# Keys and heads turned by a transposing DMA from pass 8 on, the first state product behind the first numerators, merge work in another order (hybrid RG-LRU and mLSTM block, 8 cores)

## The chip, the cores and the metric

The kernel runs on the 8 cores of one Trainium2 chip. The batch of 16 sequences is cut over the cores, two sequences of 2048 tokens each, and the cores exchange nothing. The metric is device time in microseconds of the slowest core, and every comparison is with the kernel before on the same chip.

## What is computed

The block reads `x` (tokens by 1024 channels), normalises it, projects it to 7176 columns, runs two token mixers on it, merges them and projects back. What matters here is the second mixer, four heads of 256 channels, in chunks of 128 tokens, and the merge:

```python
    c = jax.nn.silu(causal_dwconv(m_x, ml_conv_w, ml_conv_b))
    q = heads(headwise(c, ml_w_q))
    k = heads(headwise(c, ml_w_k)) * (1.0 / math.sqrt(DH_M))
    v = heads(headwise(m_x, ml_w_v))
    ...
        num = jnp.einsum("bhjs,bhse->bhje", s_qk, v_) + \
            e_inter[..., None] * jnp.einsum("bhjd,bhde->bhje", q_, C)
    ...
        C_new = decay[..., None, None] * C + jnp.einsum("bhs,bhsd,bhse->bhde", wg, k_, v_)
    ...
    h_m = (h_m - mu) * lax.rsqrt(var + EPS) * ml_norm_g.astype(jnp.float32).reshape(H_M, DH_M)
    h_m = h_m.reshape(B, S, D_M) + ml_skip.astype(jnp.float32) * c.astype(jnp.float32)
    y_m = (h_m * jax.nn.silu(m_z.astype(jnp.float32))).astype(dt)

    y = jax.nn.sigmoid(gate_r) * jnp.einsum("bsr,rd->bsd", y_r, w_branch_r) + \
        jax.nn.sigmoid(gate_m) * jnp.einsum("bsm,md->bsd", y_m, w_branch_m)
    out = jnp.einsum("bsd,de->bse", y, w_out)
    return x + rms_norm(out, g_post)
```

## The kernel before, in words

A core walks through 8 tiles of 512 tokens (tiles 0 to 3 are its first sequence, 4 to 7 its second). A tile has four passes, one for each pair of 128-channel blocks of the first mixer and one head of the second. There are 32 passes; pass P belongs to tile t = P // 4 and head h = P % 4. The activations lie with channels on the partitions.

Within a pass the second mixer needs two changes of layout. **The keys**: the products with the state need the convolved input `cbf` (channels by tokens) with tokens on the partitions. `keys` lets TensorE transpose its eight 128x128 blocks into a PSUM bank (line 420), and ScalarE copies the bank to `cb` (line 779). **The heads**: the normalised outputs `hn` (tokens by channels, written by `heads_scale` on ScalarE, line 753) must go back to channels by tokens. `heads_back` lets TensorE transpose eight blocks into a bank (line 428), and VectorE's `heads_out` reads that bank (lines 1103 and 1113) and writes `ymT`, the input of one half of the merge.

A head's four chunks of 128 tokens go through three steps on TensorE: the scores (line 459), the state product of keys and values (line 468, PSUM banks 6 and 7, which VectorE's `state` empties into `Cst`, line 1064), and the numerators (lines 479 and 483), which VectorE's `step_b` reads (lines 1071, 1073, 1076). The second part of the numerators needs `Cbf`, the state scaled by ScalarE (line 796).

The merge and the output projection of tile t-1 are spread over the passes of tile t. A pass has 11 gaps between its own parts, numbered 0 to 10. The 32 merge items of a tile are `gr` and `gm` (gates: eight matmuls with `xnT`, line 490, then a tanh on ScalarE, line 808) and `br` and `bm` (branches: eight matmuls with `yrT` or `ymT`, line 504, then one instruction on VectorE, lines 1123 and 1125). They take one gap each in passes h = 0, 1 and 2; after a `bm`, GpSimd adds the two products into `yT` (line 1381). The eight half output blocks `o` (line 514) take gaps of the pass with h = 3, with squares on ScalarE (line 816), a small chain for the root on GpSimd (lines 1387 to 1392) and two steps on VectorE (lines 1144 and 1153).

The order of each engine is written out by hand: all five engines have a loop over P that calls the same parts, and semaphores tie them together. All PSUM results but the state product take six banks in rotation (`fill` in the tensor part): a new result waits until the one that took the same bank six fills earlier has been read. Weights come through two rings of eight slots, `ringH` for the passes and `ringG` for merge and output. From the second use of a row on, SyncE loads it from a bf16 copy in device memory: a load is issued when the use eight places earlier has ended. SyncE's instructions also wait in order, so whatever waits there holds the loads behind it.

At the head of a pass come, on TensorE, the values (line 401), the queries (line 412, which need both casts of `cbf` by GpSimd, line 1353), the key transposes, gap 0, in some passes a block of transposed `x` (line 343), the head transposes of the pass before, and the gate products of the first mixer (lines 437 and 439) around gap 1.

## Time and profile before

| | |
|---|---|
| median of 3 runs | 1539.37 us (1538.21 to 1541.38) |
| profiled execution, own time | 1538.17 us |
| its span (slowest core, core 1) | 1536.4 us |
| spans of the 8 cores | 1530.2 to 1536.4 us |
| mean granted TensorE clock, by core | 0.987 to 0.990 |
| TensorE busy | 1434.8 us, 93% |
| ScalarE, VectorE, GpSimd busy | 66%, 65%, 27% |
| busy share of the DMA engines by the two main queues | 47.6% and 10.8% |

A row of the timeline gives the start, the duration, the engine, the line, the operation with its tiles, how many like instructions it merges, and in brackets how long the engine had been idle before it and what ended that. Matmuls overlap: the time that one row takes from TensorE is read from its start to the start of the row behind it, not from its duration. The time of a device run holds some 2 us beside the span of its slowest core.

### The profile page before, as it was taken

Reading aid. Unit: us, or ns where it says so; the run is one execution under the profiler, and the core shown is the slowest. Engines: PE = TensorE matmul, PEld = TensorE weight load, DVE = VectorE, ACT = ScalarE, POOL = GpSimd, SP = SyncE. Lnnn points to the kernel's source line nnn. Section 1 sums busy time; section 2 is a strip of 40 time slices with the busy share of each in tenths; the row PEclk is TensorE's granted clock in tenths of the full one; section 3 lists DMA queues with packets and bytes.
Section 4 is the critical chain, followed back from the end, with each engine's and each line's share of the span. In section 5 each row is a group of like instructions: output and inputs, shape, how many; then the busy total and the mean of one; then the engine's idle time right before and its main releaser. Section 6 shows DMA issues by size and latency. Waiting matters only on the chain.

```text
span 1536.4 us, 24786 instructions; the slowest of 8 cores (1530.2 to 1536.4 us)
## 1 busy us (share of the span) xinstructions
PE 1434.8 (93%) x8192; PEld 761.4 (50%) x8192; DVE 997.8 (65%) x1851; ACT 1019.1 (66%) x1687; POOL 412.0 (27%) x765
## 2 busy tenths in 40 slices
PE   4878899999999999999999999999999999999897
PEld 2444455554555555555555445555455555555443
DVE  2665866577665876667766686658766576666623
ACT  4776777676677767767776667767677776656512
POOL 4532333323212222212322221222322123222112
PEclk9898999999999999999999999999999999999999
DMA  9976699875744365452853537444664436445374
GB/s 185 202 174 133 115 244 236 182 183 166 220 141 133 124 198 152 131 152 90 240 151 105 171 114 216 144 131 124 182 182 131 138 111 192 117 131 164 103 207 130
DMA packets 119502, 243.60 MB, mean 159 GB/s; under 512 B 13264, under 2 KB 13776, under 8 KB 119376
## 3 DMA queue, kind: packets, MB, share of 16 engines
q1 hardware_dynamic: 106608, 218.87, 47.6%
q0 software_dynamic: 12768, 23.15, 10.8%
q8 instruction: 67, 1.10, 0.3%
q14 instruction: 59, 0.48, 0.1%
HBM read 227.36 MB, written 37.75 MB: 173 GB/s over the span
## 4 chain that ended last, share of the span: by engine, by line
PE 71%; DVE 10%; ACT 8%; POOL 5%; issue 4%; DMA 2%; DVEq 0%; POOLq 0%; SPq 0%; ACTq 0%
PE ps L335 22%; PE ps L490 13%; PE ps L504 13%; PE ps L449 6%; PE ps L514 4%; DVE s_u L1000 3%; PE ps L391 2%; PE ps L468 1%; POOL s_cbf L1353 1%; PE ps L483 1%; POOL s_rs L1373 1%; ACT s_sqj L816 1%; PE ps L412 1%; PE ps L356 1%; ACT s_hn L753 1%
## 5 line engine op out<-in xcount | busy, mean ns | idle before, releaser
L335 PE MATMUL ps<-s_xnT,s_ringH 128*128 128x512 bf16 x2048 | 473.2, 379 | 1.3 <-DVE s_to_ L1071 1.3
L335 PEld LDWEIGHTS ps<-s_xnT,s_ringH 128*128 128x128 bf16 x2048 | 198.1, 98 | 221.2 <-DVE s_to_ L1071 3.9
L490 PE MATMUL ps<-s_xnT,s_ringG 128*128 128x512 bf16 x1024 | 243.3, 381 | 12.1 <-DVE s_xnT L936 10.0
L1381 POOL TENSOR_TENSOR s_yT<-s_ty 128x512 bf16<-128x512 f32 x64 | 83.8, 1309 | 339.7 <-DVE s_ty L1125 339.7
L808 ACT ACTIVATE s_trm<-ps 128x512 f32<-128x512 f32 x128 | 76.7, 599 | 134.5 <-PE ps L490 134.5
L490 PEld LDWEIGHTS ps<-s_xnT,s_ringG 128*128 128x128 bf16 x1024 | 98.8, 98 | 120.8 <-DVE s_xnT L936 11.0
L1000 DVE SCALAR_TENSOR_TENSOR s_u<-s_rxf,s_pv,s_u 128x512 f32<-128x512 f32 x192 | 147.8, 770 | 4.5
L1347 POOL CAST s_ubf<-s_u 128x512 bf16<-128x512 f32 x64 | 39.4, 616 | 347.4 <-DVE s_u L1000 347.4
L740 ACT ACTIVATE s_szm<-ps 128x512 f32<-128x512 f32 x64 | 38.2, 597 | 137.2 <-PE ps L335 137.2
L449 PE MATMUL ps<-s_ringH,s_xnT 128*128 128x256 bf16 x1024 | 125.5, 277 | 0.0
L514 PE MATMUL ps<-s_ringG,s_yT 128*128 128x512 bf16 x512 | 118.9, 382 | 4.1 <-DVE s_ty L1144 2.6
L504 PE MATMUL ps<-s_ymT,s_ringG 128*128 128x512 bf16 x512 | 121.1, 379 | 0.2 <-DVE s_ymT L1113 0.2
L504 PE MATMUL ps<-s_yrT,s_ringG 128*128 128x512 bf16 x512 | 121.3, 380 | 0.0
L449 PEld LDWEIGHTS ps<-s_ringH,s_xnT 128*128 128x128 bf16 x1024 | 101.1, 99 | 14.1 <-issue 0.3
L1064 DVE SCALAR_TENSOR_TENSOR s_Cst<-s_Cst,s_gcol,ps 128x514 f32<-128x514 f32 x112 | 83.2, 743 | 25.1 <-ACT s_Cbf L796 24.7
L1125 DVE SCALAR_TENSOR_TENSOR s_ty<-s_trm,ps 128x512 f32<-128x512 f32 x64 | 44.0, 687 | 84.8 <-PE ps L504 84.7
L1123 DVE SCALAR_TENSOR_TENSOR s_ty<-s_trm,ps 128x512 f32<-128x512 f32 x64 | 44.0, 687 | 82.7 <-PE ps L504 75.6
L796 ACT ACTIVATE s_Cbf<-s_Cst,s_gcol 128x514 bf16<-128x514 f32 x120 | 87.1, 726 | 1.7 <-DVE s_Cst L1059 1.4
L735 ACT ACTIVATE ps<-ps 128x512 f32<-128x512 f32 x64 | 37.3, 582 | 73.2 <-PE ps L335 72.9
L1071 DVE SCALAR_TENSOR_TENSOR s_to_<-s_to_,ps 128x257 f32<-128x257 f32 x128 | 53.5, 418 | 49.6 <-PE ps L483 43.3
L514 PEld LDWEIGHTS ps<-s_ringG,s_yT 128*128 128x128 bf16 x512 | 49.8, 98 | 59.2 <-DVE s_ty L1144 3.0
L504 PEld LDWEIGHTS ps<-s_ymT,s_ringG 128*128 128x128 bf16 x512 | 49.8, 98 | 56.5 <-DVE s_ymT L1113 0.8
(142 smaller groups left out, 2559.9 us busy)
## 6 DMA issues: line engine op xcount, KB each, us to landing
s_ringH<-wbf SPq DMA_DIRECT2D x280, 256.0 KB, 2.8
s_ringG<-wbf SPq DMA_DIRECT2D x280, 256.0 KB, 2.8
s_xt<-x SPq DMA_DIRECT2D x64, 512.0 KB, 5.7
out<-s_xt SPq DMA_DIRECT2D x32, 512.0 KB, 3.6
s_ringH<-wbig POOLq DMA_DIRECT2D x40, 256.0 KB, 6.3
wbf<-s_ringH SPq DMA_DIRECT2D x40, 256.0 KB, 5.9
s_ringG<-wbig POOLq DMA_DIRECT2D x40, 256.0 KB, 8.9
wbf<-s_ringG SPq DMA_DIRECT2D x40, 256.0 KB, 8.5
```

The source lines that it names most:

```text
L335: i = E.do(e.matmul(bank(b), ringH[:, s, k, :], xnT[:, tb, k, :], start=k == 0, stop=k == KC - 1))
L449: i = E.do(e.matmul(bank(b)[:, s2 * 256:(s2 + 1) * 256].rearrange("p (a c) -> p a c", a=2), xnT[:, tb, k, t0:t0 + 128], ringH[:, s:s + 2, ...
L490: i = E.do(e.matmul(bank(b), ringG[:, s, k, :], xnT[:, it[1] % 3, k, :], start=k == 0, stop=k == KC - 1))
L504: i = E.do(e.matmul(bank(b), ringG[:, s, k, :], y[:, t % 2, k, :], start=k == 0, stop=k == KC - 1))
L514: i = E.do(e.matmul(bank(b).rearrange("p (a c) -> p a c", a=4), yT[:, k, sub * 128:(sub + 1) * 128], ringG[:, s - 3:s + 1, k, :], start=k ...
L796: E.do(e.activation(Cbf[:, sub % 2, :, 0:257], Cst[:, h, :, 0:257], AF.Copy, scale=gcol[:, t % 2, 32 + sub * 4 + h:33 + sub * 4 + h])).the ...
L808: E.do(e.activation(trm[:, g, :], bank(b), AF.Tanh, scale=0.5)).then_inc(emptied[b], 1)
L1000: E.do(e.scalar_tensor_tensor(u32[:, p2, :], rxf[:, p2, jj:jj + T], pv[:, PV_RCW + jj, c:c + 1], u32[:, p2, :], ALU.mult, ALU.add)).then_i ...
L1064: E.do(e.scalar_tensor_tensor(Cst[:, h, :, 0:257], Cst[:, h, :, 0:257], gcol[:, t % 2, 32 + sub * 4 + h:33 + sub * 4 + h], dc, ALU.mult, A ...
L1071: E.do(e.scalar_tensor_tensor(to_[:, sub, 0:257], to_[:, sub, 0:257], 1.0, bank(b)[:, 128:385], ALU.add, ALU.mult)).then_inc(emptied[b], 1)
L1123: E.do(e.scalar_tensor_tensor(t1m, trm[:, 0, :], 1.0, bank(b), ALU.add, ALU.mult)).then_inc(emptied[b], 1)
L1381: E.do(e.tensor_tensor(yT[:, j, :], t1m, y2, ALU.add)).then_inc(sem("y_up"), 1)
```

## The change

From pass 8 on the keys, and from pass 8 to pass 30 the heads, are transposed by a DMA that SyncE issues, from SBUF to SBUF: `keys_turn` at the head of the pass, `heads_turn` after gap 1 of the next pass. TensorE's transposes, their PSUM banks and ScalarE's copy of the keys are left out there. `heads_scale` moves on ScalarE from the head of the pass behind the copies of values and queries and the state read; `heads_out` moves on VectorE from before gap 1 to behind gap 2. From pass 4 on the first state product of a pass stands behind the first numerators, on TensorE and on VectorE. In the merge each `gr` but the first stands ahead of the `bm` of the block before it. The last half output block moves from gap 9 to gap 10. With heads by DMA, VectorE does the second convolution `r_conv(Q, 1)` before `heads_shift`. Some loads of `x` rows are issued one or two gaps sooner.

```diff
+TURN = 8
...
-GAPS_OUT = (2, 3, 5, 6, 7, 8, 9, 9)
+GAPS_OUT = (2, 3, 5, 6, 7, 8, 9, 10)
...
+def merge_order(t):
+
+    order = [("gr", t, 0), ("br", t, 0), ("gm", t, 0)]
+    for j in range(7):
+        order += [("gr", t, j + 1), ("bm", t, j), ("br", t, j + 1), ("gm", t, j + 1)]
+    return order + [("bm", t, 7)]
...
+    cb = sb("cb", [128, 2, NSUB, 128], BF16)
...
+    hT = sb("hT", [128, NSUB, 2, 128], BF16)
...
-        for (dh, g), it in zip(GAPS_MERGE, [(k, t - 1, j) for j in range(8) for k in ("gr", "br", "gm", "bm")]):
+        for (dh, g), it in zip(GAPS_MERGE, merge_order(t - 1)):
...
+    def keys_by_dma(P):
+        return P >= TURN
+
+    def heads_by_dma(P):
+        return TURN <= P < NP - 1
...
         def keys(P):
+            if keys_by_dma(P):
+                return
...
         def heads_back(P):
+            if heads_by_dma(P):
+                return
...
+        def outer(P, sub):
             if not closes(P, sub):
-                for key in (("ct", P), ("v", P, sub // 2)):
-                    vb, vn = table.of[key]
+                vb, vn = table.of[("v", P, sub // 2)]
+                E.wait_ge(emptied[vb], vn)
+                if keys_by_dma(P):
+                    E.wait_ge(sem("c_turned"), 16 * (P - TURN + 1))
+                else:
+                    vb, vn = table.of[("ct", P)]
                     E.wait_ge(emptied[vb], vn)
                 E.wait_ge(sem("wva_col"), P + 1)
                 b = fill(("dc", P, sub), BDC)
                 for kc in range(2):
-                    i = E.do(e.matmul(ps[:, BDC + kc, 0:257], cb[:, sub, kc * 128:(kc + 1) * 128], wva[:, sub, 0:257], start=True, stop=True))
+                    i = E.do(e.matmul(ps[:, BDC + kc, 0:257], cb[:, kc, sub, :], wva[:, sub, 0:257], start=True, stop=True))
                 i.then_inc(full[b], 1)
...
+            if P < 4:
+                outer(P, 0)
+            if P > 0:
                 out_gates(P, 0)
             gap(P, 2)
             step_b(P, 0)
+            if P >= 4:
+                outer(P, 0)
             gap(P, 3)
             step_a(P, 1)
+            outer(P, 1)
...
         def heads_scale(P):
             E.wait_ge(sem("nmr_up"), P + 1)
             if P > 0:
-                look(E, ("ht", P - 1))
+                if heads_by_dma(P - 1):
+                    E.wait_ge(sem("h_turned"), 16 * (P - TURN))
+                else:
+                    look(E, ("ht", P - 1))
...
+                if sub == 0 and hf == 0 and t + 2 < NT:
+                    look(E, ("x", t + 2, NSUB - 1))
                 E.flush()
-                e.activation(sqj[:], bank(b), AF.Square, accum_out=ss2[:, sub % 2, hf:hf + 1]).then_inc(sem("o_sq"), 1)
+                e.activation(xs[:, 0:T], bank(b), AF.Square, accum_out=ss2[:, sub % 2, hf:hf + 1]).then_inc(sem("o_sq"), 1)
...
             if P > 0:
-                heads_scale(P - 1)
+                if not heads_by_dma(P - 1):
+                    heads_scale(P - 1)
                 values(P)
             else:
                 out_gates(0, 0)
             queries(P)
             keys(P)
             state_read(P, 0)
+            if heads_by_dma(P - 1):
+                heads_scale(P - 1)
             gap(P, 0)
             rg_tanh(P, 0)
...
         def heads_out(P):
             t, h = P // 4, P % 4
-            b = look(E, ("ht", P))
+            if heads_by_dma(P):
+                E.wait_ge(sem("h_turned"), 16 * (P - TURN + 1))
+            else:
+                b = look(E, ("ht", P))
             for e2 in range(2):
                 c = 2 * h + e2
                 E.wait_ge(sem("scm_up"), 2 * P + e2 + 1)
-                i = E.do(e.scalar_tensor_tensor(c32[:, P % 2, e2, :], bank_bf(b)[:, e2 * 512:(e2 + 1) * 512], pv[:, PV_MNG, c:c + 1], c32[:, P % 2, e2, :], ALU.mult, ALU.add))
-                i.then_inc(emptied[b] if e2 == 1 else sem("m_t1"), 1)
+                if heads_by_dma(P):
+                    c4 = c32[:, P % 2, e2, :].rearrange("p (s c) -> p s c", s=NSUB)
+                    i = E.do(e.scalar_tensor_tensor(c4, hT[:, :, e2, :], pv[:, PV_MNG, c:c + 1], c4, ALU.mult, ALU.add))
+                    i.then_inc(sem("h_read") if e2 == 1 else sem("m_t1"), 1)
...
-            if P > 0:
+            if P > 0 and not heads_by_dma(P - 1):
...
             step_a(P, 0)
-            state(P, 0)
+            if P < 4:
+                state(P, 0)
             rg_input(P, 1)
             gap(P, 2)
             if more and h == 3:
                 gate_peaks(t + 1)
             step_b(P, 0)
+            if P >= 4:
+                state(P, 0)
+            if heads_by_dma(P - 1):
+                heads_out(P - 1)
...
-                out_scale(t - 1, 3)
+                out_scale(t - 1, 3, (0,))
+            if Q < NP and heads_by_dma(P):
+                r_conv(Q, 1)
             heads_shift(P)
             gap(P, 10)
-            if Q < NP:
+            if Q < NP and not heads_by_dma(P):
                 r_conv(Q, 1)
             if outs:
+                out_scale(t - 1, 3, (1,))
                 out_sum(t - 1, 2)
                 out_sum(t - 1, 3)
...
+        def keys_turn(P):
+            E.wait_ge(sem("cbf_up"), 2 * P + 2)
+            look(E, ("pv", P - 1, 3))
+            E.do(e.dma_start_transpose(out=cb[:].rearrange("p k s c -> p (k s) c"), in_=cbf[:].rearrange("p k c -> p (k c)"))).then_inc(sem("c_turned"), 16)
+
+        def heads_turn(P):
+            E.wait_ge(sem("hn_up"), 4 * P + 4)
+            if P > TURN:
+                E.wait_ge(sem("h_read"), P - TURN)
+            E.do(e.dma_start_transpose(out=hT[:].rearrange("p s e c -> p (s e) c"), in_=hn[:].rearrange("p s c -> p (s c)"))).then_inc(sem("h_turned"), 16)
...
+            if keys_by_dma(P):
+                keys_turn(P)
...
+            if heads_by_dma(P - 1):
+                heads_turn(P - 1)
...
+            if h == 2 and t > 0:
+                rows_in(("r", t - 1, 2))
             if prev:
                 rows_out(t - 1, 1)
...
+            if h == 2 and t > 0:
+                rows_in(("r", t - 1, 3))
+            if h == 3:
+                rows_in(("x", t + 2, 0))```

What the diff does to the order of the instructions is shown at three places. First GpSimd at the end of pass 11 (h = 3), where `s_ms` and the second `s_rs` belong to the last half output block and `s_cbf` are the casts that the queries of pass 12 need. Before:

```order
L1373 TENSOR_TENSOR s_rs<-s_epsv,s_neghalf 128x4
L1387 TENSOR_TENSOR s_ms<-s_ss 128x1
L1389 TENSOR_SCALAR s_ms<-s_ms 128x1
L1392 TENSOR_TENSOR s_rs<-s_ms,s_neghalf 128x1
L1353 CAST s_cbf<-s_c 128x512 x2
L1362 MEMSET s_to_ 128x4
L1366 CAST s_wva<-s_gcol 128x4
L1347 CAST s_ubf<-s_u 128x512
```

and after:

```order
L1429 TENSOR_TENSOR s_rs<-s_epsv,s_neghalf 128x4
L1409 CAST s_cbf<-s_c 128x512 x2
L1418 MEMSET s_to_ 128x4
L1422 CAST s_wva<-s_gcol 128x4
L1403 CAST s_ubf<-s_u 128x512
L1443 TENSOR_TENSOR s_ms<-s_ss 128x1
L1445 TENSOR_SCALAR s_ms<-s_ms 128x1
L1448 TENSOR_TENSOR s_rs<-s_ms,s_neghalf 128x1
```

The three instructions of the output block have gone behind both casts of `cbf` and behind the cast of `ubf`. The second place is TensorE at the head of pass 12 (h = 0), from the queries to the item of gap 3. Before:

```order
L412 MATMUL ps<-s_cbf,s_wM 128x512 x4
L420 MATMUL ps<-s_ident,s_cbf 128x128 x8
L490 MATMUL ps<-s_xnT,s_ringG 128x512 x8
L428 MATMUL ps<-s_ident,s_hn 128x128 x8
...
L459 MATMUL ps<-s_qT,s_cbf 128x128 x2
L468 MATMUL ps<-s_wva,s_cb 128x257 x2
L449 MATMUL ps<-s_ringH,s_xnT 128x256 x16
L490 MATMUL ps<-s_xnT,s_ringG 128x512 x8
L479 MATMUL ps<-s_wva,s_smT 128x257
L483 MATMUL ps<-s_Cbf,s_qT 128x257 x2
L504 MATMUL ps<-s_ymT,s_ringG 128x512 x8
```

and after:

```order
L427 MATMUL ps<-s_cbf,s_wM 128x512 x4
L515 MATMUL ps<-s_xnT,s_ringG 128x512 x8
...
L478 MATMUL ps<-s_qT,s_cbf 128x128 x2
L468 MATMUL ps<-s_ringH,s_xnT 128x256 x16
L515 MATMUL ps<-s_xnT,s_ringG 128x512 x8
L504 MATMUL ps<-s_wva,s_smT 128x257
L508 MATMUL ps<-s_Cbf,s_qT 128x257 x2
L493 MATMUL ps<-s_wva,s_cb 128x257 x2
L515 MATMUL ps<-s_xnT,s_ringG 128x512 x8
```

Both rows of eight transposes are gone, the state product (`s_wva,s_cb`) has moved behind the numerators, and gap 3 holds a gate item where a `bm` stood. The third place is VectorE in pass 11 (h = 3), where `s_gl` is the scan of the gate peaks for the next tile. Before:

```order
L1103 SCALAR_TENSOR_TENSOR s_c<-ps,s_pv,s_c 128x512 x2
L1113 TENSOR_TENSOR s_ymT<-s_c,s_szm 128x512 x2
L1006 SCALAR_TENSOR_TENSOR s_u<-s_ti,s_u 128x512
L1047 TENSOR_TENSOR s_smT<-ps,s_maskT 128x128
L1064 SCALAR_TENSOR_TENSOR s_Cst<-s_Cst,s_gcol,ps 128x2x257
L1006 SCALAR_TENSOR_TENSOR s_u<-s_ti,s_u 128x512
L963 SCALAR_TENSOR_TENSOR s_gl<-s_gA,s_Gext 4x512
L1071 SCALAR_TENSOR_TENSOR s_to_<-s_to_,ps 128x257
L1073 BN_STATS s_stats<-s_to_ 128x6
L1076 BN_AGGR s_mv<-s_stats 128x2
L1047 TENSOR_TENSOR s_smT<-ps,s_maskT 128x128
```

and after:

```order
L1046 SCALAR_TENSOR_TENSOR s_u<-s_ti,s_u 128x512
L1087 TENSOR_TENSOR s_smT<-ps,s_maskT 128x128
L1046 SCALAR_TENSOR_TENSOR s_u<-s_ti,s_u 128x512
L1003 SCALAR_TENSOR_TENSOR s_gl<-s_gA,s_Gext 4x512
L1111 SCALAR_TENSOR_TENSOR s_to_<-s_to_,ps 128x257
L1113 BN_STATS s_stats<-s_to_ 128x6
L1116 BN_AGGR s_mv<-s_stats 128x2
L1104 SCALAR_TENSOR_TENSOR s_Cst<-s_Cst,s_gcol,ps 128x2x257
L1148 SCALAR_TENSOR_TENSOR s_c<-s_hT,s_pv,s_c 128x512 x2
L1163 TENSOR_TENSOR s_ymT<-s_c,s_szm 128x512 x2
L1087 TENSOR_TENSOR s_smT<-ps,s_maskT 128x128
```

The state update and the four instructions of `heads_out` now stand between the first chunk's statistics and the second chunk's mask (`s_smT`), which the second numerators need.

## Rows read from the trace of the kernel before

**Rows 1.** Section 1 of the page: engine, busy us, share, instructions
```profile
PE 1434.8 (93%) x8192; PEld 761.4 (50%) x8192; DVE 997.8 (65%) x1851; ACT 1019.1 (66%) x1687; POOL 412.0 (27%) x765
```

**Rows 2.** Timeline, TensorE, every idle stretch from pass 14 to pass 16
```profile
652.03 1.90 PE L490 MATMUL ps<-s_xnT,s_ringG 128*128 128x512 bf16 x8 [1.66 <-DVE s_xnT L936]
...
697.37 0.39 PE L439 MATMUL ps<-s_ubf,s_wx 128*128 128x512 bf16 x1 [0.22 <-ACT s_wva L764]
698.16 0.38 PE L437 MATMUL ps<-s_ubf,s_wa 128*128 128x512 bf16 x1 [0.40 <-POOL s_ubf L1347]
699.26 0.28 PE L459 MATMUL ps<-s_qT,s_cbf 128*128 128x128 bf16 x2 [0.51 <-ACT s_cb L779]
...
707.66 0.40 PE L483 MATMUL ps<-s_Cbf,s_qT 128*128 128x257 bf16 x2 [0.15 <-ACT s_Cbf L796]
716.87 1.90 PE L514 MATMUL ps<-s_ringG,s_yT 128*128 128x512 bf16 x8 [0.52 <-DVE s_ty L1144]
740.21 1.02 PE L412 MATMUL ps<-s_cbf,s_wM 128*128 128x512 bf16 x4 [1.87 <-POOL s_cbf L1353]
```

**Rows 3.** Timeline, TensorE at the head of pass 16
```profile
741.07 0.61 PE L420 MATMUL ps<-s_ident,s_cbf 128*128 128x128 bf16 x8
741.51 1.89 PE L490 MATMUL ps<-s_xnT,s_ringG 128*128 128x512 bf16 x8
743.24 0.61 PE L428 MATMUL ps<-s_ident,s_hn 128*128 128x128 bf16 x8
```

**Rows 4.** Section 6 of the page: issues, KB each, median us from issue to landing
```profile
s_ringG<-wbf SPq DMA_DIRECT2D x280, 256.0 KB, 2.8
```

**Rows 5.** Timeline, GpSimd at the end of pass 15
```profile
734.52 1.01 POOL L1373 TENSOR_TENSOR s_rs<-s_epsv,s_neghalf 128x4 f32<-128x4 f32 x1 [0.87 <-DVE s_epsv L1090]
...
737.61 2.45 POOL L1353 CAST s_cbf<-s_c 128x512 bf16<-128x512 f32 x2
```

**Rows 6.** Timeline, the last block of x before pass 14
```profile
647.58 0.61 PE L343 MATMUL ps<-s_ident,s_xs 128*128 128x128 bf16 x8
...
648.52 2.32 DVE L1000 SCALAR_TENSOR_TENSOR s_u<-s_rxf,s_pv,s_u 128x512 f32<-128x512 f32 x3
...
650.76 1.22 DVE L936 TENSOR_TENSOR s_xnT<-ps,s_pv 128x1024 bf16<-128x1024 bf16 x1
```

**Rows 7.** Timeline, first numerators of pass 20 and what VectorE makes of them
```profile
929.08 0.74 DVE L1064 SCALAR_TENSOR_TENSOR s_Cst<-s_Cst,s_gcol,ps 128x514 f32<-128x514 f32 x1
...
931.61 1.89 PE L504 MATMUL ps<-s_ymT,s_ringG 128*128 128x512 bf16 x8
...
931.95 0.42 DVE L1071 SCALAR_TENSOR_TENSOR s_to_<-s_to_,ps 128x257 f32<-128x257 f32 x1 [1.52 <-PE ps L483]
...
932.94 0.18 DVE L1076 BATCH_NORM_AGGREGATE s_mv<-s_stats 128x2 f32<-128x6 f32 x1
```

**Rows 8.** Timeline, ScalarE at the head of pass 16
```profile
737.99 2.06 ACT L753 ACTIVATE s_hn<-s_to_,s_nmr,s_rs 128x256 bf16<-128x256 f32 x4
...
739.96 1.54 ACT L764 ACTIVATE s_wva<-ps,s_gcol 128x256 bf16<-128x256 f32 x4
...
741.38 1.09 ACT L773 ACTIVATE s_qT<-ps 128x512 bf16<-128x512 f32 x2
```

**Rows 9.** Timeline, TensorE and VectorE in pass 15, and heads_out in pass 16
```profile
694.14 1.04 PE L401 MATMUL ps<-s_wv,s_mxb 128*128 128x256 bf16 x8
...
703.45 1.27 DVE L963 TENSOR_TENSOR_SCAN s_gl<-s_gA,s_Gext 4x512 f32<-4x512 f32 x1
...
704.65 0.39 DVE L1071 SCALAR_TENSOR_TENSOR s_to_<-s_to_,ps 128x257 f32<-128x257 f32 x1
...
743.96 1.41 DVE L1103 SCALAR_TENSOR_TENSOR s_c<-ps,s_pv,s_c 128x512 f32<-128x512 bf16 x2 [2.82 <-PE ps L428]
...
745.28 1.28 DVE L1113 TENSOR_TENSOR s_ymT<-s_c,s_szm 128x512 bf16<-128x512 f32 x2
```

**Rows 10.** Timeline, TensorE in the last merge
```profile
1470.69 3.22 PE L490 MATMUL ps<-s_xnT,s_ringG 128*128 128x512 bf16 x8 [2.03 <-DMA s_ringG<-wbf]
```

59 lines of the change are left out of this document (28 added, 31 removed).

## The prediction

> **What bounds the kernel now.** Three views, in this order. The first section of the page has TensorE busy for 1434.8 of 1536.4 us, with ScalarE and VectorE near two thirds [rows 1], so the first question is where TensorE's 101.6 idle microseconds are. The second view is TensorE's timeline with its idle stretches. From pass 8 on it is dense: a tile has seven waits and they add up to 5.3 us [rows 2]. They are one of 1.66 us for the last block of x, three of together 1.13 us at the head of the pass with h = 3, two of 0.15 and 0.52 us inside that pass, and one of 1.87 us for the casts of `cbf` at its end. The third view is the other engines' timeline around each wait, to see what is late next once TensorE does less. The reader is to see that a transposed block saves its whole time only where nobody else is late, and in the pass with h = 3 ScalarE and VectorE are.
>
> **TensorE's transposes.** Eight of them take 0.44 us from start to start, 741.07 to 741.51 [rows 3]; the head transposes have the same duration in the same group. The keys go in 24 passes and the heads in 23, which is 10.8 and 10.1 us. Outside h = 3 there are 18 key blocks and 17 head blocks, at 0.45 and 0.44: 15.6 us. The 6 passes with h = 3 are costed below, as a whole.
>
> **The casts of `cbf`.** GpSimd starts the root for the heads at 734.52, is done at 735.53, and starts the casts only at 737.61 [rows 5]; between lie the three small instructions of the last half output block. They now stand behind. TensorE reaches the queries 1.73 us later too, as that block (an item takes 1.73 us, 741.51 to 743.24 [rows 3]) now stands between convolution and values. The casts end two microseconds sooner, at about 738.0; even with the 2.45 us that two casts can take [rows 5] that is ahead of the queries. The wait of 1.87 us goes at all 6 tile ends: -11.2 us. What is late next is the same block's scaling and sums on VectorE, 1.7 us later, which the first `br` item waits for only after 5.6 us of the pass.
>
> **The last block of x.** It is transposed at 647.58, but VectorE first does three steps of `r_conv`, from 648.52, and reads it at 650.76 [rows 6]; the bank's next user waits 1.66 us [rows 2]. From pass 9 on `r_conv` comes earlier, so the read starts about 2.2 us sooner; without key and head banks the next user of that bank comes 3.5 us after the block (values, queries and an item) instead of 2.2 us. The wait goes in the 5 passes 10, 14, 18, 22 and 26: -8.3 us.
>
> **The state product behind the numerators.** Call S the start of a pass's values. The product's two banks must be empty before the second product, and now only 0.22 + 1.73 + 0.11 = 2.06 us lie between the numerators' end and that point. VectorE starts `step_b` 0.34 us after TensorE has gone on (931.61 to 931.95), reaches its last part 0.99 us later, and then needs about 0.15 + 0.74 us for the state [rows 7]: 2.2 us. TensorE so waits 0.2 us in h = 0, and some 0.2 more in h = 1 and 2, where an item of gap 2 runs on VectorE just then. With the exposed weight load I take 0.35 us in each of 21 passes from pass 4 on: +7.4 us; pass 7 adds 0.3. The bounds are 0 (if `step_b` overlaps more) and 0.7 us.
>
> **ScalarE at the head of a pass.** `hn` now stands behind: values from S + 0.65, 1.42 us; queries 1.0; the state read, taken at the 0.7 us of the like-sized update [rows 7]; `hn` 1.97 (737.99 to 739.96) [rows 8]; so `hn` ends near S + 5.8, and gap 0's tanh near S + 6.3. The scores take that tanh's bank at S + 6.06, since six fills now reach back to it. That is +0.2 us in 17 passes, 3.4 us, between 0 and 0.5 each. The removed copy of the keys (1.05 us of ScalarE) is what keeps this small.
>
> **The pass with h = 3.** It has no merge items, so TensorE arrives early and its six passes are paced by the others. Before, S is 694.14 and the second numerators end their wait at 707.66, S + 13.5; the next output item starts at 716.87, S + 22.7 [rows 2, 9]. Now VectorE does the gate scan until about S + 9.9 (before 703.45, S + 9.3, to 704.65), `step_b` to S + 10.9, the state to S + 11.6, `heads_out` for 1.41 + 1.28 us [rows 9], about 2.6 with overlap, and then the mask, S + 14.5. The second numerators wait for that mask, 1.0 us later than before, and the chain behind it (gate exponentials, squares, roots, scaling) carries 0.9 us of it to the item at S + 22.7. So these passes gain no transposes and lose 0.9 us each: 6 x 0.9 = +5.4 us. Their bounds are -0.9 us (only the transposes count) and +3 us. TensorE then idles in this pass in four pieces of 0.6 to 1.3 us. A wait of 1.87 us left the matmuls behind it at full speed (eight in 1.73 us [rows 2, 3]), whereas behind one of 2.03 us eight took 3.22 us, most of them at the lower of the two levels, 1.2 instead of 2.4 GHz [rows 2, 10]; I count no clock loss.
>
> **The DMAs.** 47 transposes of 256 KB each are added to SyncE's queue. No row shows one; the nearest is the plain load of 256 KB, 2.8 us from issue to landing [rows 4]. The keys are issued about S + 0.3 and wanted at S + 10.2 (h < 3) or S + 8.4 (h = 3). The heads are issued at S + 6 and wanted at S + 12.4, with 1 us to spare, or at S + 11.6 for h = 3. So a landing of up to 5.6 us costs nothing, and above it each microsecond costs first the six passes, above 7.3 us all of them. I take 3 to 5.5 us. SyncE's loads behind `heads_turn` wait with it for up to 6 us; a ring that is eight uses ahead covers that. The Trainium skill's page "Advanced Engine Details and Errata" (X-Bar Transpose) says that such a DMA is as fast as a regular one; by that rule the landing would be about the 2.8 us of the row. Its page "VectorE: DVE Perf Modes" (The three transpose paths) gives 1309 ns for one 128x128 block and points the other way: eight in a row would be, as an estimate from that page, 10.5 us. No run here shows either yet.
>
> **The tail.** Output and sums of tile 6 end 1.7 us later, and SyncE's loads for the last merge stand behind them; the wait of 2.03 us [rows 10] grows: +1.8 us. The merge's own order costs nothing: it gives the first `bm` one more gap, which the later `heads_out` needs.
>
> **Sum.** -15.6 - 11.2 - 8.3 + 7.4 + 0.3 + 3.4 + 5.4 + 1.8 = -16.8 us, against the profiled execution's own 1538.2 us: 1521.4. That execution lies 1.2 us under the median, so 1522 on the median's scale.
>
> **Rivals.** (a) The transposes land late. Mechanism: `heads_out` waits on VectorE, and the mask of the second chunk, `gate_shift` and TensorE behind it. At a landing of 8 us: 17 x 0.7 + 6 x 2.4 = 26 us more, 1548; at 11 us, 17 x 3.7 + 6 x 5.4 = 95 us more, 1617. It decides the sign from a landing of about 7.6 us. For it: eight blocks may go one after another, four times the plain load's 2.8 us; against it: the same bytes, and queues that are half busy. 0.24. (b) The small waits don't come (VectorE's parts overlap more, h = 3 only loses its transposes): 1538.2 - 35.1 + 1.8 - 5.4 = 1500 at the end, 1511 with half of them. For it: VectorE was idle for 1.52 us before `step_b` [rows 7]. 0.15. (c) The pieces of idle time in h = 3 come together and TensorE's clock falls to the lower level after them, about 2 us each time as in rows 10: 6 x 2 = 12 us, 1534. 0.14. (d) The waits of 1.87 and 1.66 us are only handed on to the next late engine, 19.5 us given back: 1541, no change. 0.05. My forecast: 0.42.
>
> **The numbers.** About 0.2%, 3.1 us, is what a measurement of this kernel can tell. Faster is the forecast, (b) and (c): 0.71; the same is (d): 0.05; slower is (a): 0.24. The range 1506 to 1552 leaves out the far half of (a) and the end of (b). The likeliest case alone spans 1514 to 1529.
>
> **What would show it.** The landing of `s_cb` and `s_hT` in section 6 of the page, under 5.6 us if right. No wait for `s_cbf` at the tile ends and none for `s_xnT` from pass 10 on. Waits of 0.2 to 0.5 us for `s_Cst` before the second state product. In h = 3, waits for `s_smT` of about a microsecond, and a tile that is 3.6 us shorter. A wait for `s_hT` on VectorE that reaches TensorE would make the prediction wrong, as would granted clocks below full in the middle of the run.

## The result and the profile after

The changed kernel takes 1547.62 us (median of 6 runs, from 1545.57), the kernel before 1539.41 us beside it. The ratio is 1.0056 with a 95% interval of 1.0045 to 1.0067: it is 0.56% slower, some 8.6 us. The forecast was 1522 us and faster; the time lies inside the range of 1506 to 1552, on the other side of no change. The ratios leave out runs in which one half of the chip had a lower clock, which is why the medians of three kernels below (`tanh_first` 1565 us, `product_old` 1601 us, `old_merge` 1614 us) lie far above what their ratios say.

The profile's first section after the change, the row of the DMA packets from the second, and the list of TensorE's waits (us in total, times, longest):

```profile
span 1546.3 us, 24062 instructions; the slowest of 8 cores (1539.7 to 1546.3 us)
PE 1423.0 (92%) x7816; PEld 738.9 (48%) x7816; DVE 1001.0 (65%) x1851; ACT 997.4 (65%) x1663; POOL 417.8 (27%) x765
DMA packets 169130, 255.87 MB, mean 165 GB/s; under 512 B 62896, under 2 KB 63408, under 8 KB 169008
...
PE ps L427 <- POOL s_cbf L1409: 11.2, 5, 3.3
...
PE ps L493 <- DMA s_cb<-s_cbf: 8.7, 5, 3.4
PE ps L515 <- DMA s_ringG<-wbf: 8.6, 6, 1.7
PE ps L493 <- DVE s_Cst L1104: 7.9, 16, 1.2
PE ps L539 <- ACT s_tr L745: 6.6, 6, 1.2
...
PE ps L350 <- DVE s_to_ L1111: 5.1, 8, 1.0
...
PE ps L468 <- ACT s_tr L745: 2.9, 10, 0.3
```

TensorE is busy 11.8 us less than in [rows 1], 1434.8 to 1423.0, and idle for 123.3 us instead of 101.6. So the work did leave the engine, and more idle time came than work went. The waits that the change aimed at are gone: no `s_cbf` at a tile's end (the 11.2 us that the list still has for it are five waits of the start-up, the last of them 196 us in), no `s_xnT` from pass 10 on. In their place stand waits for a DMA (`s_cb`, `s_ringG`), for VectorE's state update, and for a tanh of ScalarE (`s_tr`).

Where they stand, from TensorE's timeline, in the order of h = 0, h = 1 and h = 3 (start, us, line, operands; in brackets the idle time before and what ended it):

```profile
567.08 1.89 PE L515 MATMUL ps<-s_xnT,s_ringG 128*128 128x512 bf16 x8 [1.10 <-DMA s_ringG<-wbf]
576.39 0.38 PE L493 MATMUL ps<-s_wva,s_cb 128*128 128x257 bf16 x2 [0.92 <-DMA s_cb<-s_cbf]
582.62 0.39 PE L529 MATMUL ps<-s_ymT,s_ringG 128*128 128x512 bf16 x1 [0.75 <-DVE s_ymT L1163]
...
618.55 1.92 PE L468 MATMUL ps<-s_ringH,s_xnT 128*128 128x256 bf16 x16 [0.29 <-ACT s_tr L745]
624.88 0.39 PE L493 MATMUL ps<-s_wva,s_cb 128*128 128x257 bf16 x2 [0.29 <-DVE s_Cst L1104]
...
708.16 1.89 PE L539 MATMUL ps<-s_ringG,s_yT 128*128 128x512 bf16 x8 [1.19 <-ACT s_tr L745]
...
713.60 0.39 PE L493 MATMUL ps<-s_wva,s_cb 128*128 128x257 bf16 x2 [1.16 <-DVE s_Cst L1104]
716.33 0.28 PE L504 MATMUL ps<-s_wva,s_smT 128*128 128x257 bf16 x1 [0.59 <-DVE s_smT L1087]
```

One reading helps with all of them. The idle time in brackets counts from the modelled end of the matmul before, and eight matmuls of 512 columns start 1.73 us after each other while they show as 1.89. From start to start each of these waits costs 0.17 us more than its bracket, and a wait shorter than that has no bracket at all: the two of pass 13 (618.55, 624.88) cost 0.47 and 0.46 us, together with 0.23 unlisted before them, where TensorE saves 0.89 us on transposes.

The table gives what each kernel below does to the four passes of tile 5 (20 to 23). A pass is counted from the first matmul of its values to that of the next; before they take 47.10, 45.15, 46.26 and 43.36 us. The passes are read from one trace of each kernel, that of its slowest core. The last column is the ratio of the times, with its interval.

| kernel | h=0 | h=1 | h=2 | h=3 | ratio to before |
|---|---|---|---|---|---|
| changed | +1.19 | +0.20 | -0.81 | +1.00 | 1.0056 [1.0045, 1.0067] |
| no_dma | -0.77 | +0.71 | -0.68 | +1.27 | 1.0057 [1.0044, 1.0071] |
| keys_only | +0.85 | -0.09 | -0.79 | +0.36 | 1.0003 [0.9992, 1.0014] |
| heads_only | -0.17 | +1.13 | +0.13 | +1.94 | 1.0126 [1.0091, 1.0162] |
| gap10 | -1.26 | -0.01 | 0.00 | -0.01 | 0.9964 [0.9951, 0.9977] |
| x_early | -1.03 | -0.01 | -1.84 | +1.37 | 0.9978 [0.9955, 1.0001] |
| product_only | +0.27 | +0.46 | +0.19 | -0.10 | 1.0041 [1.0024, 1.0058] |
| merge_only | -0.01 | +0.10 | +0.81 | -0.01 | 1.0070 [1.0041, 1.0098] |
| product_old | +6.22 | +0.40 | -1.42 | +0.63 | 1.0213 [1.0196, 1.0230] |
| old_merge | +6.04 | -0.28 | -1.83 | +0.99 | 1.0374 [1.0313, 1.0436] |
| tanh_first | -0.73 | -0.50 | -1.52 | +1.62 | 1.0010 [0.9987, 1.0032] |
| no_start_keys | +0.96 | +0.20 | -0.79 | +0.99 | 1.0022 [1.0011, 1.0032] |
| mixed | -0.84 | -0.34 | -2.29 | +2.84 | 0.9936 [0.9914, 0.9958] |
| mixed2 | -1.26 | -0.42 | -2.29 | 0.00 | 0.9843 [0.9804, 0.9882] |
| mixed3 | -0.56 | -0.50 | -2.29 | -0.34 | 0.9836 [0.9822, 0.9850] |

### The profile page after: what moved, and what is told of

Its sections match the earlier page's. It is cut to its first block, busy times and chain, and to the rows that moved or that the text cites. A ratio compares the mean times of both kernels' runs of the same rounds, so it can differ in the third digit from the quotient of the medians.

```text
span 1546.3 us, 24062 instructions; the slowest of 8 cores (1539.7 to 1546.3 us)
## 1 busy us (share of the span) xinstructions
PE 1423.0 (92%) x7816; PEld 738.9 (48%) x7816; DVE 1001.0 (65%) x1851; ACT 997.4 (65%) x1663; POOL 417.8 (27%) x765
## 2 busy tenths in 40 slices
DMA packets 169130, 255.87 MB, mean 165 GB/s; under 512 B 62896, under 2 KB 63408, under 8 KB 169008
## 4 chain that ended last, share of the span: by engine, by line
PE 61%; DVE 13%; ACT 8%; issue 7%; DMA 5%; POOL 3%; SPq 2%; DVEq 0%; POOLq 0%; ACTq 0%
PE ps L350 19%; PE ps L515 12%; PE ps L529 11%; PE ps L468 5%; PE ps L539 4%; PE ps L406 2%; DMA s_hT<-s_hn 2%; DMA s_ringG<-wbf 1%; DVE s_ti L1057 1%; ACT s_hn L788 1%; DVE s_Cst L1104 1%; PE ps L427 1%; DVE s_u L1040 1%; PE ps L493 1%; PE ps L416 1%
## 5 line engine op out<-in xcount | busy, mean ns | idle before, releaser
L350 PE MATMUL ps<-s_xnT,s_ringH 128*128 128x512 bf16 x2048 | 473.8, 380 | 5.1 <-DVE s_to_ L1111 5.1
L350 PEld LDWEIGHTS ps<-s_xnT,s_ringH 128*128 128x128 bf16 x2048 | 198.4, 98 | 226.1 <-DVE s_to_ L1111 8.7
L515 PE MATMUL ps<-s_xnT,s_ringG 128*128 128x512 bf16 x1024 | 241.6, 381 | 10.2 <-DMA s_ringG<-wbf 8.6
L1040 DVE SCALAR_TENSOR_TENSOR s_u<-s_rxf,s_pv,s_u 128x512 f32<-128x512 f32 x192 | 159.8, 833 | 4.5
L515 PEld LDWEIGHTS ps<-s_xnT,s_ringG 128*128 128x128 bf16 x1024 | 99.9, 98 | 124.9 <-issue 14.5
L845 ACT ACTIVATE s_trm<-ps 128x512 f32<-128x512 f32 x128 | 76.7, 599 | 123.6 <-PE ps L515 121.0
L468 PE MATMUL ps<-s_ringH,s_xnT 128*128 128x256 bf16 x1024 | 125.5, 277 | 4.5 <-ACT s_tr L745 2.9
L539 PE MATMUL ps<-s_ringG,s_yT 128*128 128x512 bf16 x512 | 119.0, 379 | 8.9 <-ACT s_tr L745 6.6
L529 PE MATMUL ps<-s_ymT,s_ringG 128*128 128x512 bf16 x512 | 122.3, 379 | 2.4 <-DVE s_ymT L1163 2.4
L529 PE MATMUL ps<-s_yrT,s_ringG 128*128 128x512 bf16 x512 | 121.9, 381 | 0.0
L468 PEld LDWEIGHTS ps<-s_ringH,s_xnT 128*128 128x128 bf16 x1024 | 99.7, 99 | 20.1 <-ACT s_tr L745 5.1
L1403 POOL CAST s_ubf<-s_u 128x512 bf16<-128x512 f32 x64 | 39.4, 616 | 248.5 <-DVE s_u L1040 248.1
L1046 DVE SCALAR_TENSOR_TENSOR s_u<-s_ti,s_u 128x512 f32<-128x512 f32 x64 | 46.7, 730 | 86.5 <-ACT s_ti L749 86.0
L833 ACT ACTIVATE s_Cbf<-s_Cst,s_gcol 128x514 bf16<-128x514 f32 x120 | 87.4, 728 | 15.2 <-DVE s_Cst L1104 11.4
L1175 DVE SCALAR_TENSOR_TENSOR s_ty<-s_trm,ps 128x512 f32<-128x512 f32 x64 | 43.9, 686 | 76.6 <-PE ps L529 71.5
L1104 DVE SCALAR_TENSOR_TENSOR s_Cst<-s_Cst,s_gcol,ps 128x514 f32<-128x514 f32 x112 | 83.1, 742 | 10.2 <-ACT s_Cbf L833 6.4
L1111 DVE SCALAR_TENSOR_TENSOR s_to_<-s_to_,ps 128x257 f32<-128x257 f32 x128 | 53.3, 416 | 41.5 <-PE ps L508 36.1
L539 PEld LDWEIGHTS ps<-s_ringG,s_yT 128*128 128x128 bf16 x512 | 49.0, 98 | 64.3 <-issue 8.6
L529 PEld LDWEIGHTS ps<-s_ymT,s_ringG 128*128 128x128 bf16 x512 | 50.0, 98 | 59.3 <-DVE s_ymT L1163 5.5
## 6 DMA issues: line engine op xcount, KB each, us to landing
s_ringH<-wbf SPq DMA_DIRECT2D x280, 256.0 KB, 3.1
s_ringG<-wbf SPq DMA_DIRECT2D x280, 256.0 KB, 3.1
s_ringH<-wbig POOLq DMA_DIRECT2D x40, 256.0 KB, 7.7
wbf<-s_ringH SPq DMA_DIRECT2D x40, 256.0 KB, 5.5
s_ringG<-wbig POOLq DMA_DIRECT2D x40, 256.0 KB, 8.1
wbf<-s_ringG SPq DMA_DIRECT2D x40, 256.0 KB, 8.4
```

The costliest lines, as they stand in the source:

```text
L350: i = E.do(e.matmul(bank(b), ringH[:, s, k, :], xnT[:, tb, k, :], start=k == 0, stop=k == KC - 1))
L468: i = E.do(e.matmul(bank(b)[:, s2 * 256:(s2 + 1) * 256].rearrange("p (a c) -> p a c", a=2), xnT[:, tb, k, t0:t0 + 128], ringH[:, s:s + 2, ...
L515: i = E.do(e.matmul(bank(b), ringG[:, s, k, :], xnT[:, it[1] % 3, k, :], start=k == 0, stop=k == KC - 1))
L529: i = E.do(e.matmul(bank(b), ringG[:, s, k, :], y[:, t % 2, k, :], start=k == 0, stop=k == KC - 1))
L539: i = E.do(e.matmul(bank(b).rearrange("p (a c) -> p a c", a=4), yT[:, k, sub * 128:(sub + 1) * 128], ringG[:, s - 3:s + 1, k, :], start=k ...
L833: E.do(e.activation(Cbf[:, sub % 2, :, 0:257], Cst[:, h, :, 0:257], AF.Copy, scale=gcol[:, t % 2, 32 + sub * 4 + h:33 + sub * 4 + h])).the ...
```

## Experiments on the two DMAs

**no_dma**: all transposes back on TensorE, every other move kept.

```diff
-TURN = 8
+TURN = 32
...
-            if Q < NP and heads_by_dma(P):
+            if Q < NP and 8 <= P < NP - 1:
                 r_conv(Q, 1)
```

> The changed kernel with all keys and heads transposed by TensorE again; the other moves (last output half in gap 10, early last step of r_conv, state product behind the numerators, the merge's order) stay. Theory Q (queue: the added transposes come into a queue that is full at each tile start, and hold the ring loads, the keys and the heads back there): the waits for s_ringG and s_cb at the head of each tile go, the casts' wait of 1.87 us stays away, the last x block's 1.66 us too; the product's waits of about 0.46 us in h = 1 and h = 2 stay. -11.2 - 8.3 + 8 = -11.5 us against before, about 1528 us. Theory H (hand-on: whatever TensorE saves is given to the next late engine, DMA or not): 1538 to 1542 us, with waits for s_ringG still at the head of the tiles.

Measured: 1548.27 us, ratio 1.0057. Neither number came. The waits for `s_cb` went and those for the ring shrank, as theory Q had it, but the time is that of the changed kernel. So the DMAs as a pair cost nothing and save nothing, within some 2 us, and the 8.6 us sit in the other moves, which my forecast had at -10.0 us (-11.8 and the tail's +1.8). The kernel also keeps the earlier loads of `x` rows; no run takes these back alone.

**keys_only** (heads back on TensorE) and **heads_only** (keys back on TensorE) split the pair. Edits, one in each kernel; in keys_only the early `r_conv` stays:

```diff
     def heads_by_dma(P):
-        return TURN <= P < NP - 1
+        return False
...
     def keys_by_dma(P):
-        return P >= TURN
+        return False
```

> The changed kernel with the heads transposed by TensorE again, the keys by DMA. Theory Q: the keys' transposes issue at the tile start and are the ones that hold the queue, so the waits for s_cb at the tile start stay; the heads cost TensorE 0.44 us in 23 passes = +10 us, of which the passes with h = 3 take nothing, and ScalarE's hn goes back ahead of the values: 1545 to 1555 us. Theory T (too late chain: it is the heads' trip through DMA and the late mask that cost the waits for s_Cst, s_ymT and s_smT): those waits go, 1530 to 1538 us.

> The changed kernel with the keys transposed by TensorE again, the heads by DMA: the fourth corner beside the changed kernel, the keys-only run (1539.6 us) and the all-on-TensorE run (1548.3 us). If the two DMAs are independent, the keys' gain of 8.7 us goes: 1556 us. If the heads cost only because the two transposes and the ring loads together fill the queue at the tile's start, the heads alone are free or gain: 1541 to 1548 us.

Measured: 1539.57 us (1.0003) and 1557.85 us (1.0126). With no_dma and the changed kernel these are the four corners. The keys' DMA gains 8 us without the heads' (1.0057 to 1.0003) and 11 us with it (1.0126 to 1.0056). The heads' DMA loses 8 us with the keys' (1.0003 to 1.0056) and 11 us without (1.0057 to 1.0126). The two are nearly independent, within the intervals (heads_only's is 5.5 us to either side); theory Q, which blamed the keys, was wrong about which of the two costs. It was right about the place, though. In the traces of keys_only and no_dma, from pass 8 to 30, the keys' DMA loses 7.2 us in the passes with h = 0 and gains 4.5, 3.9 and 6.0 us in those with h = 1, 2 and 3 (1.7 of the last is a pass of no_dma in which the clock fell). A pass with h = 1 gains 0.80 us and one with h = 3 0.91, about twice the 0.45 us of the transposes; the rest is waits at the head of the pass, in h = 3 one of 0.52 us for ScalarE's copy of the keys, which goes with them.

Why the heads cost is seen on ScalarE, pass 13 of the changed kernel:

```profile
614.72 0.76 ACT L833 ACTIVATE s_Cbf<-s_Cst,s_gcol 128x514 bf16<-128x514 f32 x1
615.34 2.09 ACT L788 ACTIVATE s_hn<-s_to_,s_nmr,s_rs 128x256 bf16<-128x256 f32 x4
617.30 0.61 ACT L845 ACTIVATE s_trm<-ps 128x512 f32<-128x512 f32 x1
617.78 0.71 ACT L745 ACTIVATE s_tr<-ps,s_hba 128x512 f32<-128x512 f32 x1
```

`hn` stands for two microseconds between the state read and the first gate tanh. With the banks of keys and heads gone from the rotation, the first out gates take the bank that this tanh empties; they start at 618.55 (above), when it is done. **tanh_first** puts that tanh and the one of gap 0 ahead:

```diff
-            if heads_by_dma(P - 1):
-                heads_scale(P - 1)
             gap(P, 0)
             rg_tanh(P, 0)
+            if heads_by_dma(P - 1):
+                heads_scale(P - 1)
```

> The changed kernel with one edit: ScalarE does the tanh of gap 0 and the first gate tanh ahead of hn, as the first out gates take the bank that this gate tanh empties. Bank theory: the waits of 0.47 us in h = 1 and 2 and of 1.36 us in h = 3 before the out gates go, 17 x 0.47 + 6 x 1.36 = 16 us, of which the heads' later landing takes back up to half: 1532 to 1540 us. Chain theory: what bounds h = 3 and the second product is the chain through the heads (hn, the transpose, VectorE's heads_out, the mask), and it starts 1 to 1.5 us later now: the waits for s_Cst and s_smT grow by as much as the others shrink, 1547 to 1556 us.

Measured: ratio 1.0010 [0.9987, 1.0032], 0.46% or 7 us better than the changed kernel. The row at the same place has no wait any more, but the other theory's growth came too, in h = 3:

```profile
613.54 1.91 PE L468 MATMUL ps<-s_ringH,s_xnT 128*128 128x256 bf16 x16
...
707.88 0.39 PE L493 MATMUL ps<-s_wva,s_cb 128*128 128x257 bf16 x2 [2.51 <-DVE s_Cst L1104]
```

The bank is the price in h = 1 and 2 (each 0.7 us shorter than in the changed kernel, as the table says); in h = 3 the time only moves from the out gates to the second product, 0.6 us worse. Both theories hold, each in its own passes.

**no_start_keys**: keys by TensorE in h = 0 only.

```diff
     def keys_by_dma(P):
-        return P >= TURN
+        return P >= TURN and P % 4 != 0
```

> The changed kernel with the keys transposed by TensorE in the passes with h = 0 only; by DMA in the others. Queue theory (at a tile's start the DMA engines are busy for the whole time with ring loads, rows and outputs, and a transpose issued there lands after 8 to 10 us): the waits for s_cb go (8.7 us listed in five places, and the slow stretch of 1.5 us behind the longest), the transposes come back in 6 passes (2.7 us), so about -7 us against the changed kernel: 1540 us; the other landings stay at 3.4 to 4 us. If instead the transposes as such hold the ring loads (each of them 1056 small packets), the wait for s_ringG at the tile's start also goes, which the keys-only and all-on-TensorE runs speak against: 1533 us. If something else is late right behind (hn, s_ymT): 1546 us.

Measured: 1542.50 us, ratio 1.0022, 5 us better than the changed kernel. SyncE at the start of pass 12 of the changed kernel, and the landing of the two transposes over the whole run there (view of the tile, its first line and last), then the keys' landing in this kernel:

```profile
559.88 2.35 SPq L1573 DMA_DIRECT2D s_ringG<-wbf  x4
...
564.26 2.09 SPq L1573 DMA_DIRECT2D s_ringG<-wbf  x4
566.40 5.40 SPq L1598 DMA_TRANSPOSE s_cb<-s_cbf  x1
...
573.65 1.77 SPq L1604 DMA_TRANSPOSE s_hT<-s_hn  x1
...
L1598 SPq DMA_TRANSPOSE s_cb<-s_cbf x24: 1237/1237/5401, 386.3 to 1427.4; - x24
DMA to landing us min/median/max: 3.3/3.8/10.4
...
L1604 SPq DMA_TRANSPOSE s_hT<-s_hn x23: 1232/1237/3096, 435.1 to 1432.6; - x23
DMA to landing us min/median/max: 3.0/3.4/8.0
```

```profile
L1598 SPq DMA_TRANSPOSE s_cb<-s_cbf x18: 1237/1237/1352, 423.4 to 1420.3; - x18
DMA to landing us min/median/max: 3.3/3.7/6.0
...
PE ps L515 <- DMA s_ringG<-wbf: 2.7, 4, 1.0
```

The instruction of a transpose takes SyncE 1.24 us; behind eight ring loads at a tile's start it takes up to 5.4. In the changed kernel the keys of a pass with h = 0 are issued 2.3 to 9.2 us into the pass, where the forecast had 0.3, and land after 6.6 to 10.4 us. With h = 1 they land after 3.6 to 6.3 us, with h = 2 and 3 after 3.3 to 4.0.

Nearly all of the gain is in one place. In the traces the passes with h = 0 are 6.1 us shorter in sum, and 5.4 of that is pass 8. There the changed kernel waits longest, and the eight matmuls behind the wait take 3.27 us instead of 1.89:

```profile
393.04 0.38 PE L493 MATMUL ps<-s_wva,s_cb 128*128 128x257 bf16 x2 [3.36 <-DMA s_cb<-s_cbf]
393.25 3.27 PE L515 MATMUL ps<-s_xnT,s_ringG 128*128 128x512 bf16 x8
```

At the later tile starts the transposes on TensorE cost about what the wait did. The waits for `s_ringG` shrink, from 8.6 us in six places to 2.7 in four, but don't go: 0.96 us in pass 12 of this kernel too. The load that pass 12 waits for is issued at 559.88 in the changed kernel, ahead of the pass's transpose at 566.40, so that transpose can't hold it; TensorE's own transposes put the item that wants it 0.44 us later. What sets the landing of that load beyond this, no run separates.

**product_old** takes back the state product's move in the changed kernel:

```diff
-            if P < 4:
-                outer(P, 0)
+            outer(P, 0)
...
-            if P < 4:
-                state(P, 0)
+            state(P, 0)
```

> The changed kernel with the first state product and its state update straight behind the scores again, as before the change. If the product's move is what costs (theory P): the waits for s_Cst of line 1104 (7.9 us listed in 16 places, each with about 0.17 us more that the list leaves out, 10.6 us) go and nothing comes in their place: 1537 us or less. If it is the DMAs (theory Q): the keys are then wanted 3 us earlier in a pass, the waits for s_cb at the tile start grow from 8.7 us to some 25 us, and the kernel is slower than the changed one, 1550 to 1565 us.

Measured: 1.0213 by the ratio, 33 us above the kernel before and 24 above the changed one. The waits for the keys are larger than theory Q's 25 us:

```profile
PE ps L493 <- DMA s_cb<-s_cbf: 40.5, 13, 8.2
```

A long one costs more than its row in that list, since TensorE's clock is at the lower of its two levels behind it: behind the wait of 5.29 us that ends at 949.65 the granted clock is 0.50 for 4 us. So the product's move is not free (next section) but needed once the keys come by DMA at a tile's start.

## Experiments on the other moves, one at a time on the kernel before

**gap10**: the last output half in gap 10.

```diff
-GAPS_OUT = (2, 3, 5, 6, 7, 8, 9, 9)
+GAPS_OUT = (2, 3, 5, 6, 7, 8, 9, 10)
...
-                out_scale(t - 1, 3)
+                out_scale(t - 1, 3, (0,))
             heads_shift(P)
...
             if outs:
+                out_scale(t - 1, 3, (1,))
                 out_sum(t - 1, 2)
```

> The kernel before with one edit: the last output half stands in gap 10 instead of gap 9, and VectorE scales that half behind the shift of the heads. The casts' wait of 1.87 us goes in 6 places. Theory H (hand-on): the same time comes back at the head of the tile as a wait for the first ring load or another engine, 1536 to 1541 us, no change. Theory Q: without transposes on the queue nothing is late there, -11 us, 1528 us.

Measured: 0.9964, -5.5 us. It lies between the two. All waits for the casts at the tile ends are gone, but the tile gains 1.26 us where it goes best (short waits for ScalarE's copies and for GpSimd's cast take the rest), and where the first ring load is late it is all handed on. Pass 24:

```profile
1098.83 0.61 PE L420 MATMUL ps<-s_ident,s_cbf 128*128 128x128 bf16 x8
1101.64 3.48 PE L490 MATMUL ps<-s_xnT,s_ringG 128*128 128x512 bf16 x8 [2.20 <-DMA s_ringG<-wbf]
```

The eight matmuls behind that wait take 3.48 us instead of 1.89, at a granted clock of 0.52, and the pass is 1.92 us longer than before.

**x_early**: the second convolution step of `r` ahead of the heads' shift from pass 8 on.

```diff
+            if Q < NP and 8 <= P < NP - 1:
+                r_conv(Q, 1)
             heads_shift(P)
             gap(P, 10)
-            if Q < NP:
+            if Q < NP and not 8 <= P < NP - 1:
                 r_conv(Q, 1)
```

> The kernel before with one edit: from pass 8 on VectorE's last r_conv step stands ahead of the heads' shift, so that the read of the last x block comes sooner. Whole gain (forecast): 5 x 1.66 = -8.3 us, 1531 us. Partly handed on: the two moved steps make the convolution of the next pass wait 0.49 us as in the all-on-TensorE run, 5 x 1.17 = -5.9 us, 1533.5 us. Handed on whole: 1539 us.

Measured: 0.9978, -3.4 us, with an interval that just reaches no change. In h = 2 the gain is whole, 1.84 us, and the pass with h = 0 gains 1.03: GpSimd's two casts take 1.45 us there instead of 2.45 [rows 5]; why, no row shows. This is the wait that gap10 removes, here shortened from 1.87 us [rows 2]:

```profile
739.14 1.02 PE L412 MATMUL ps<-s_cbf,s_wM 128*128 128x512 bf16 x4 [0.74 <-POOL s_cbf L1355]
```

The pass with h = 3 gives the gain back. ScalarE's `hn` at the head of pass 15, here and in the kernel before:

```profile
692.22 2.08 ACT L753 ACTIVATE s_hn<-s_to_,s_nmr,s_rs 128x256 bf16<-128x256 f32 x4 [1.97 <-DVE s_nmr L1095]
```

```profile
693.80 2.07 ACT L753 ACTIVATE s_hn<-s_to_,s_nmr,s_rs 128x256 bf16<-128x256 f32 x4 [0.58 <-DVE s_nmr L1095]
```

The pass starts at 691.18 here and at 694.14 before [rows 9], so `hn` starts 1.04 us into the pass instead of 0.34 us ahead of it: it waits for the shift, which now stands behind 1.5 us of convolution. TensorE then waits in short pieces, and in two of the five tiles its granted clock falls behind them. A stretch of x_early (from and to, length, TensorE's busy time, granted clock, DMA share, GB/s), and rows of TensorE in it and just ahead:

```profile
696.00:701.00 5.00, 4.28 (x21) 0.69 0.10 39
...
695.07 0.39 PE L437 MATMUL ps<-s_ubf,s_wa 128*128 128x512 bf16 x1 [0.43 <-ACT s_wva L764]
697.68 0.28 PE L459 MATMUL ps<-s_qT,s_cbf 128*128 128x128 bf16 x2 [0.53 <-ACT s_cb L779]
698.16 3.43 PE L449 MATMUL ps<-s_ringH,s_xnT 128*128 128x256 bf16 x16
```

The sixteen matmuls of the out gates take 3.43 us instead of 1.91; pass 15 is 3.02 us longer than before, pass 23, where the clock held, 1.37.

**product_only**: the product's move from pass 4 on.

```diff
+        def outer(P, sub):
             if not closes(P, sub):
...
             step_b(P, 0)
+            if P >= 4:
+                outer(P, 0)
...
-            state(P, 0)
+            if P < 4:
+                state(P, 0)
...
             step_b(P, 0)
+            if P >= 4:
+                state(P, 0)
```

> The kernel before with one edit: from pass 4 on the first state product and its update stand behind the first numerators. The all-on-TensorE run was 0.71 us longer than before in the passes with h = 1, where nothing else differs. Theory P (the move costs 0.6 to 0.7 us in every pass of 27, in two pieces: a wait for s_Cst before the second product, and the out gates starting sooner than their bank is free): +16 to +19 us, 1555 to 1558 us. Theory F (my forecast's term, 0.35 us a pass from pass 4 on): +8 us, 1547 us. Theory N (the move is free in this kernel because the other edits made VectorE late): 1540 us.

Measured: 1.0041, +6.3 us, nearest to my forecast's term (+7.7) and well under half of theory P. From pass 8 on the passes with h = 0, 1 and 2 are 0.27, 0.46 and 0.20 us longer, where I took 0.35; in the trace pass 4 alone adds 4.3 us, which the other kernels with this move don't show. The row in pass 13 is the one that was forecast:

```profile
622.39 0.39 PE L470 MATMUL ps<-s_wva,s_cb 128*128 128x257 bf16 x2 [0.29 <-DVE s_Cst L1074]
```

**merge_only**: the merge's new order, `gr` of the next block ahead of `bm`.

```diff
-[(k, t, j) for j in range(8) for k in ("gr", "br", "gm", "bm")]
+    order = [("gr", t, 0), ("br", t, 0), ("gm", t, 0)]
+    for j in range(7):
+        order += [("gr", t, j + 1), ("bm", t, j), ("br", t, j + 1), ("gm", t, j + 1)]
```

> The kernel before with the merge's new order on all engines (the first branch item of m one gap later, gm three items sooner); the keys' bank is laid out by halves as in the changed kernel; nothing else. In the all-on-TensorE run the passes 5 and 6, to which neither the early r_conv nor the last output half reaches, are 0.71 and 1.14 us longer than before, and in the run with the product's move alone only 0.47 and 0.20. Theory M (the order is not free: 0.24 us in h = 1 and 0.94 us in h = 2, where the next convolution waits for VectorE's s_to_): 7 x 1.2 = +8.3 us, 1547.5 us. Theory F (my forecast: the order costs nothing): 1539 us, and the +1.2 us a tile come only with the product's move.

The kernel also keeps the changed kernel's layout of the keys. Measured: 1.0070, with a wide interval, but half of that is not the edit's. The four runs in which every core was granted a clock of 0.987 or more lie at 1543 to 1546 us, 4 to 6 us above the kernel before; in the longer ones that the ratio counts the slowest cores show 0.963 to 0.979, and the others still span at most 1544 us. In the trace, of one of these four runs, the last pass starts 5.2 us later than before, mostly by the 0.7 to 1.1 us of each pass with h = 2. TensorE and VectorE in pass 14:

```profile
690.87 1.90 PE L406 MATMUL ps<-s_mxb,s_dgM 128*128 128x512 bf16 x8
693.45 0.82 PE L350 MATMUL ps<-s_xnT,s_ringH 128*128 128x512 bf16 x3 [0.68 <-DVE s_to_ L1108]
...
686.03 0.69 DVE L1170 SCALAR_TENSOR_TENSOR s_ty<-s_trm,ps 128x512 f32<-128x512 f32 x1
692.98 0.42 DVE L1108 SCALAR_TENSOR_TENSOR s_to_<-s_to_,ps 128x257 f32<-128x257 f32 x1
```

In the new order one more `bm` step of VectorE (0.69 us, 686.03) falls ahead of the last chunk of h = 2, where it has no gap left: it reads the last numerators 0.7 us later, and TensorE's next projection wants their bank. In the kernel before VectorE waited twice for TensorE in that stretch.

The four moves one by one come to -5.5 - 3.4 + 6.3 + 10.8 = +8.2 us. That this is near no_dma's +8.8 is luck: with merge_only's 5.2 instead of its ratio they come to +2.6. The table shows where the other 6 us are. In h = 1, 2 and 3 of tile 5 the four add up to no_dma's passes within 0.17 us; in h = 0 they add up to -2.03 us and no_dma has -0.77. There gap10 and x_early save the same wait, the one for the casts, and it can be saved once.

**old_merge**: the old order in the changed kernel (the same lines the other way round).

> The changed kernel with the merge's old order, all else kept. Theory M: -7 to -8 us, 1540 us, with the wait for s_to_ before the convolution in h = 2 gone. Against it (the order was needed, since heads_out comes later and the first branch item of m waits for it at the tile's start): the waits for s_ymT at the tile's start grow from 1.1 to 2.8 us, 7 x 1.7 = +12 us, so 1552 us; both together about 1547 us.

Measured: a ratio of 1.0374, which is not the edit's alone. In passes 8 to 10 of the profiled run the granted clock is 0.81 for 140 us with TensorE busy throughout, and four cores span 1585 to 1590 us; the other four span 1555.5 to 1563.0 us, 1.2 to 1.7% over the kernel before. The wait that stands right ahead of this stretch, and the stretch (from and to, length, TensorE's busy time, granted clock, DMA share, GB/s):

```profile
392.54 0.38 PE L490 MATMUL ps<-s_wva,s_cb 128*128 128x257 bf16 x2 [4.86 <-DMA s_cb<-s_cbf]
...
393.00:533.00 140.00, 140.00 (x648) 0.81 0.51 143
```

Whether the wait brought the stretch, no run shows: product_old waits 8.17 us at the same place, and 6 us later its granted clock is back at 1.00. From pass 12 to the start of the last pass, where the clock is undisturbed, this kernel is 20 us slower than the changed kernel. That is the mechanism that the expectation names against theory M, at 20 us instead of 12. In pass 12 VectorE waits for the late heads, and TensorE for VectorE:

```profile
602.40 1.41 DVE L1145 SCALAR_TENSOR_TENSOR s_c<-s_hT,s_pv,s_c 128x512 f32<-128x512 bf16 x2 [2.28 <-DMA s_hT<-s_hn]
603.73 1.29 DVE L1160 TENSOR_TENSOR s_ymT<-s_c,s_szm 128x512 bf16<-128x512 f32 x2
...
604.47 1.21 PE L526 MATMUL ps<-s_ymT,s_ringG 128*128 128x512 bf16 x2 [3.98 <-DVE s_ymT L1160]
```

A wait of 2.5 to 4.4 us at the start of each tile from pass 12 on, and matmuls at the lower clock level behind it. So the new order is the price of heads by DMA, and without that DMA it buys nothing.

## What pays, put together

**mixed**: the kernel before with gap10, the early `r_conv` and the keys by DMA in h = 1 and 2, the product in its old place. **mixed2**: the early `r_conv` only ahead of the pass that needs it, and from pass 5 on. **mixed3**: the keys by DMA in h = 3 too. All three keep the changed kernel's earlier loads of `x` rows.

The three edits, each against the kernel named before it (mixed against product_old with the merge in its old order):

```diff
     def keys_by_dma(P):
-        return P >= TURN
+        return P >= TURN and P % 4 in (1, 2)
...
     def heads_by_dma(P):
-        return TURN <= P < NP - 1
+        return False
```

```diff
-            if Q < NP and TURN <= P < NP - 1:
+            if Q < NP and P >= 4 and P % 4 == 1:
                 r_conv(Q, 1)
```

```diff
-        return P >= TURN and P % 4 in (1, 2)
+        return P >= TURN and P % 4 in (1, 2, 3)
```

> What the runs so far say pays, put together: the kernel before with the last output half in gap 10 (-5.6 us measured), the early r_conv step (-5.9 us if partly handed on) and keys by DMA from the third tile on only in the passes with h = 1 and 2, with the state product in its old place (12 passes at 0.45 us = -5.4 us). Heads all on TensorE, the merge in its old order. Sum 1539.5 - 17 = 1522.5 us. If transposes in h = 1 and 2 also land late, at the product wanted about 6.4 us after the pass's start: a wait for s_cb there, 1530 us or more.

> The mixed kernel with the early r_conv step only in the passes with h = 1 from pass 5 on, not in all from pass 8 on. In the runs x_early and mixed the pass with h = 3 was 1.4 to 3.0 us longer than before: there hn starts 1.4 us later, since the heads' shift stands behind the moved step, TensorE waits in five small pieces and its granted clock falls to 0.66 to 0.69 for the 5 us behind. Theory S (the early step is what delays the shift; only the one behind the last x block is needed): the pass with h = 3 is as long as before, 5 x 2.3 us and one more x wait of 1.66 us less: 1529.5 - 13 = 1516.5 us. Theory H (the time gained in h = 2 comes back in h = 3 whatever is moved, since ScalarE and VectorE pace it): 1529 us.

> The mixed2 kernel with the keys by DMA in the passes with h = 3 too. In mixed2 that pass waits 0.22, 0.40 and 0.50 us at its head, the last for ScalarE's copy of the keys, which goes with the transposes. Forecast's step (h = 3 is paced by the others and gains nothing from transposes that leave TensorE): 1516 us, no change. Theory S (with the heads' shift in time, ScalarE's copy of 1.05 us and TensorE's 0.45 us are both on the path there): -0.5 to -1.1 us in 6 passes, 1510 to 1513 us. If the transpose lands after the product that wants it, 5.2 us into the pass: 1518 us or more.

Measured: 1529.46, 1516.19 and 1513.05 us, ratios 0.9936, 0.9843 and 0.9836. mixed missed its sum by 7 us, and its passes with h = 3 alone, 2.76 to 3.06 us longer than before in each of the five, lose 14: at 5 to 10 us into each of them the granted clock is 0.66 or 0.67. mixed2 is 13.3 us faster than mixed, 1.8 of it in pass 6, where mixed has `r_conv` in its old place. It shows that theory S was right: with the convolution step moved in h = 1 alone the passes with h = 3 are as long as before, to 0.12 us in each of the five, and h = 2 keeps its 2.29. The same stretch of pass 15 in mixed and in mixed2 (columns as above):

```profile
692.46:697.46 5.00, 4.28 (x22) 0.66 0.01 3
```

```profile
691.88:696.88 5.00, 4.88 (x34) 1.00 0.01 3
```

mixed3 gains 0.7 us in three of the five passes with h = 3 from 11 to 27 and 0.3 in a fourth, but in pass 15 it waits 1.12 us for `s_cb` and its clock falls (+2.25 us). Its median is 3 us below mixed2's; the intervals of the two overlap, and in the traces the passes with h = 3 come to -0.3 us in sum, the rest being two long waits of mixed2 in passes 8 and 13. mixed3 has the lowest median of all, 1.6% below the kernel before, with 1426.6 us of TensorE's work in 1511.1 us, 84.5 us idle where the changed kernel had 123.3.

## Why the prediction was wrong

Three groups of terms, forecast and measured: the keys' DMA -8.1 us (measured -8 to -11), the heads' DMA +1.3 us (-7.5 for TensorE, +3.4 for ScalarE, +5.4 for the passes with h = 3, where `heads_out` has its new place; measured +8 to +11), and the other moves -10.0 us (-11.2 - 8.3 + 7.4 + 0.3 + 1.8; measured +8.8). The step that failed is the third: each wait that a move takes away was counted as gained whole, without what stands behind the move, and the merge's new order was put at nothing. A tile was to be 3.6 us shorter; tile 5 is 1.6 us longer.

By its steps:

- **Transposes, -15.6 us, and the h = 3 passes, +5.4.** The keys' total came, 8 to 11 us measured for 8.1, but by luck: forecast were 0.45 us in each pass with h = 0, 1 and 2 and nothing in h = 3; measured (keys_only against no_dma) a loss of 0.5 to 3.3 us in five of six passes with h = 0 and gains of 0.8 in h = 1 and 0.9 in h = 3. The heads' share failed in size: +1.3 us forecast with what I counted against it, +8 to +11 measured. The chain behind it (later `hn`, later landing, later mask) was seen, but costed too low.
- **ScalarE's bank wait, 0.2 us in 17 passes.** This is the mis-sized term behind the heads. Its mechanism was right, the bank, the tanh and the place: 0.47 us with 0.23 ahead of it in h = 1 and 2, and in h = 3, where I had none, 1.19 us listed. In pass 13 the tanh ends 6.8 us into the pass (618.49), not 6.3. tanh_first gives 7 us back, about what the heads cost beyond the forecast. An absolute time of "S + 6.3 against S + 6.06" rests on a sum of eight durations; an error of 0.3 us in it doubles the term.
- **The casts, -11.2 us.** Measured -5.5 alone. I asked what is late next on VectorE, found nothing for 5.6 us, and did not ask it of the DMA: the first ring load of a tile is issued when the last output half but one has been read. In the kernel before that is at 552.06, and TensorE wants it at 560.42, 8.4 us later; in gap10 it is issued at 1092.89 and wanted at about 1099.3, 6.4 us later, and lands after about 8.6. This is rival (d)'s mechanism, to which I gave 0.05.
- **The last block of x, -8.3 us.** The wait went whole. The step that failed is one I did not write: what stands behind the moved instruction on VectorE. The heads' shift does, `hn` waits for it, and the pass with h = 3 gives back 1.4 to 3.0 us. mixed2 gains all of the term by moving the step in h = 1 only.
- **The product, +7.4 and +0.3.** Measured +6.3 alone, 3.7 to 8.9: right in mechanism, place ([rows 7]) and about right in size, 0.31 us a pass for 0.35.
- **"The merge's own order costs nothing."** Wrong: 0.7 to 1.1 us in each pass with h = 2, where one VectorE step comes ahead of a chunk that had no slack.
- **The pass with h = 3.** Forecast +0.9, measured +1.00. The chain on VectorE stands where I put it: the second numerators go on 14.6 us into pass 15 (716.33), forecast 14.5. But the comparison is luck in part. Without any DMA the pass is +1.27, from the late shift, a cost that the forecast does not have; and where the shift is in time, keys by DMA do gain there, 0.7 us a pass (mixed3). That such a pass "gains no transposes" is wrong.
- **The DMAs' landing, 3 to 5.5 us.** Right in h = 2 and 3 (keys 3.3 to 4.0 us), a little short in h = 1 (up to 6.3), wrong at a tile's start: keys 6.6 to 10.4 us and issued 2 to 9 us late, heads up to 8.0, where the median of [rows 4] says nothing of a full queue. Rival (a) had landings of 8 us in all passes; they came in one pass of four, 5 waits of together 8.7 us in TensorE's list, and no_start_keys measures them at 5 us. The rule of the Trainium skill, page "Advanced Engine Details and Errata" (X-Bar Transpose), that such a DMA is as fast as a regular one, agrees with the trace to 0.3 and 0.7 us: medians of 3.4 and 3.8 us beside the 3.1 us of the ring loads in the same run. The estimate of 10.5 us that I made from the Trainium skill's page "VectorE: DVE Perf Modes" (The three transpose paths) does not: eight blocks land together after 3.8 us in the median.
- **The tail, +1.8 us.** From the last pass's start to the end the changed kernel takes 119.5 us, before 121.3: -1.8 instead.

The other moves were -10.0 us in the sum and are +8.8 in no_dma. That difference of 19 us is most of the error of 25; the DMAs' own is some 7. Of the 19, the casts and the last block of x are short by 5.7 and 4.9 us alone and by some 6 more since they save one wait twice, the merge's order adds 5, and the product and the tail go the other way. The first cause I had in mind after the result, the full queue at the tile's start, explains 5 us of the changed kernel's time.

## What to carry to other kernels

Before an instruction is moved ahead in a queue, name what now stands behind it on that engine, in every stage where the move applies, and what waits for that; the same step gained 1.84 us in one stage and lost 1.4 to 3.0 in the next, and restricting it to the stage that needed it was worth 11 to 14 us. Two moves that shorten the same wait are not added up. A removed wait is worth the slack of the next event at that point, transfers included, and the slack of a transfer is read where its queue is full, not from a median. On an engine that is 93% busy with others near two thirds, test the moves one by one before the large one: here two small ones and the keys' DMA outside the tile's start gave 1.6%, and all of it together lost 0.6%.

## What the runs showed of the hardware

- A DMA transpose of 256 KB from SBUF to SBUF, eight blocks of 128x128 of two bytes in one instruction, takes the issuing queue 1.24 us (a plain load 0.32 us) and lands after 3.4 and 3.8 us in the median of 23 and 24. Its packets are small: 47 of them add 49,632 packets under 512 B, 1056 each. At a tile's start, behind eight queued loads, the instruction took up to 5.4 us and the landing up to 10.4.
- Several short waits can be followed by a lower clock as one long one is. Five pieces of 0.2 to 0.5 us within 4 us, none of them above 0.53 listed, stood before a stretch at a granted clock of 0.69, partly at the lower level of 1.2 GHz; the same pieces in three other tiles of x_early left it at full. Rival (c)'s mechanism is thus real in x_early and mixed, and in one pass of no_dma, at some 1.6 us each time, close to the 2 us that it was given; in the changed kernel's passes with h = 3, where TensorE waited longer in fewer pieces (1.16, 1.19 and 0.59 us), the clock stayed at full.
